# Seven quarter products for eight in two thirds of an FFN up projection

### Which function is being tuned?

```python
def conv_ffn(u, w_up, conv_w, conv_b, w_down, grid):       # u: tokens x 1024, w_up: 1024 x 5632
    h = u @ w_up
    h = dwconv3(h, conv_w, conv_b)                          # along the tokens, in rows of 64 (or 128)
    g, up = jnp.split(h, 2, axis=-1)                        # 2816 gate and 2816 up columns
    return (jax.nn.gelu(g, approximate=True) * up) @ w_down
# modulation: six vectors a layer, silu(cond) @ ada_w + ada_b
```

### What does the change do?

The FFN is worked in three parts of 6, 8 and 8 tiles. The first is made as before. In the other two each tile is one step of Strassen's scheme (a form with seven products): the weights are quartered by gate/up and by halves of the 1024 rows, the tokens' matrix by halves of its rows and of the 640 tokens, and seven products of 4 k-slices x 320 tokens replace eight. GpSimd forms the sums of the tokens' quarters once a layer (`form_sums`), the sums of the weight quarters for each tile (`weight_sums`), the low part of the gate weights and of the activation's result (`low_product`). ScalarE copies partial sums out of the bank that goes on accumulating, VectorE combines them. The buffer for the tokens' sums takes the place of the residual `uT`, which is saved to DRAM and read back. The eight steps of the fifth modulation part move from the first down projection to the value projection of the retention's first group.

```diff
-HALVES = (FT // 2 - 1, FT // 2 + 1)
+FFN_PARTS = ((0, 6), (6, 8), (14, 8))
+PLAIN = FFN_PARTS[0][1]
+SEVENS = FT - PLAIN
...
-        LAST_UNITS = (((0, 0, 4), (0, 4, 4), (0, 8, 2), (1, 0, 4), (1, 4, 4), (1, 8, 2)),
-                      ((0, 0, 4), (0, 4, 4), (0, 8, 4), (1, 4, 4), (1, 0, 4), (1, 8, 4)))
+        LAST_UNITS = (((0, 0, 4), (0, 4, 2), (1, 0, 4), (1, 4, 2)),) + (((0, 0, 4), (0, 4, 4), (1, 0, 4), (1, 4, 4)),) * 2
...
+            def weight_sums(q, before):                     # GpSimd
...
+                if q > 0:
+                    pool.wait_ge(w12_low, q)
+                link(pool.tensor_tensor(w_sum1, raw[0], raw[2], ALU.add))
+                pool.tensor_tensor(w_sum2, w_sum1, raw[3], ALU.add).then_inc(w12_ready, 1)
+                pool.wait_ge(gate_high, q + 1)
+                pool.tensor_tensor(w_low[0][:, 0:1024], ring[slot][:, 0:1024], w_high[0][:, 0:1024].bitcast(F32),
+                                   ALU.subtract).then_inc(gate_low, 1)
+                if q > 0:
+                    pool.wait_ge(w3_low, q)
+                pool.tensor_tensor(w_sum3, raw[2], raw[3], ALU.add).then_inc(w3_ready, 1)
...
+                pool.tensor_tensor(raw[2], w_sum2, raw[1], ALU.add).then_inc(w4_ready, 1)
+
+            def low_product(layer, q, n0):                  # GpSimd
+                at = q - n0
+                pool.wait_ge(acth_ready, tiles_done(layer, q))
+                pool.tensor_tensor(act_low[:, at, :], conv[:, 1, :], act_high[:, at, :].bitcast(F32), ALU.subtract
+                                   ).then_inc(act_ready, 1)
...
+                    for t in range(n0 - 2, n1 + 1):         # ScalarE, the order of a tile
+                        # w4 high(t) 1024 | up convolution(t-1) 640 | copy p6(t) 320 | gelu(t-1) 640
+                        # w1, w2 high(t+1) 1024 | copy p1(t+1) 320 | act_high(t-1) 640 | copy p7(t) 320
+                        # w3 high(t+1) 512 | gate high(t+2) 1024 | gate convolution(t) 2 x 320
...
+                    for t in range(n0 - 1, n1 + 1):         # VectorE, the order of a tile
+                        # c12(t-1) 320 | w4 low(t) 1024 | up taps(t-1) | gate x up(t-1) 640 | w1, w2 low(t+1) 1024
+                        # c22(t) 320 | c11(t+1) 320 | w3 low(t+1) 512 | gate taps(t)
...
+                    for t in range(n0 - 1, n1):             # TensorE; each product is 4 x 3 matmuls of 320 columns
+                        here, ahead = n0 <= t, t + 1 < n1
+                        if here:
+                            pe.wait_ge(w12_low, t + 1)
+                            pe.wait_ge(p1_out, t + 1)
+                            product(GATE_BANKS[t % 2], 0, 1024, sum_high[1], sum_low[1], False).then_inc(p6_full, 1)
...
+                            product(UP_BANKS[t % 2], 0, 1536, sum_high[0], sum_low[0], True).then_inc(q5_full, 1)
+                        if ahead:
+                            pe.wait_ge(gate_low, t + 2)
...
+                            product(GATE_BANKS[(t + 1) % 2], 0, 0, *u_of(U11), True).then_inc(p1_full, 1)
+                        if here:
+                            pe.wait_ge(w3_low, t + 1)
+                            pe.wait_ge(u2_out, t + 1)
+                            product(GATE_BANKS[t % 2], 1, 1024, sum_high[2], sum_low[2], False).then_inc(p7_full, 1)
+                        if ahead:
...
+                            product(SECOND_BANK, 0, 512, *u_of(U12), True).then_inc(p2_full, 1)
+                        if here:
+                            pe.wait_ge(w4_low, t + 1)
+                            pe.wait_ge(u3_out, t + 1)
+                            product(GATE_BANKS[t % 2], 1, 0, *u_of(U22), False).then_inc(c21_full, 1)
+                            pe.wait_ge(c22_ready, t + 1)
+                            product(UP_BANKS[t % 2], 1, 512, sum_high[3], sum_low[3], False).then_inc(q3_full, 1)
...
                     for c in range(2, CH):                  # retention, value projection of the first group
...
+                        for k in GAP_STEPS.get(c, ()) if led else ():
+                            gap_step(k)
```

More of the change, by code:

```diff
@@ L88, in hybrid_step @@
         xT = sb("xT", [P, KT, TOK])
-        uT = sb("uT", [P, KT, TOK])
+        with ExitStack() as place:
+            uT = sb("uT", [P, KT, TOK], place)
+        sums12 = sb("sums12", [P, 4, 4 * HALF], dt=F32R)
         common = sb("common", [P, 3 * P + 2])
@@ L212, in hybrid_step, with quarters @@
         w_low = [sb(f"w_low{s}", [P, UNIT], ffn_mem, F32R) for s in range(2)]
-        act_high = sb("act_high", [P, max(HALVES), TOK], ffn_mem, F32R)
-        act_low = sb("act_low", [P, max(HALVES), TOK], ffn_mem, F32R)
+        act_high = sb("act_high", [P, FFN_PARTS[-1][1], TOK], ffn_mem, F32R)
+        act_low = sb("act_low", [P, FFN_PARTS[-1][1], TOK], ffn_mem, F32R)
+        sums3 = sb("sums3", [P, 2, 4 * HALF], ffn_mem, F32R)
+        with ExitStack() as place:
+            pair_mem = sb("pair_mem", [P, 3 * TOK + 512], place)
+        pair_lead = sb("pair_lead", [P, 3 * TOK + 512], ffn_mem, F32R)
+        gate_half = [pair_mem[:, n * HALF:(n + 1) * HALF] for n in range(2)]
+        up_whole = [pair_mem[:, (n + 1) * TOK:(n + 2) * TOK] for n in range(2)]
+        w_sum3 = pair_mem[:, 3 * TOK:3 * TOK + 512]
+        w_sum12 = ada_mem[:, :, :].rearrange("p s m -> p (s m)")
+        w_sum2, w_sum1 = w_sum12[:, 0:512], w_sum12[:, 512:1024]
+        def quarters(flat):
+            return flat.rearrange("p (k t) -> p k t", t=HALF)
+        u_sums = [quarters(xflat[:, n * 4 * HALF:(n + 1) * 4 * HALF]) for n in range(4)]
+        u_sum1, u_sum2, u_sum3, u_sum4 = u_sums
+        U11, U12 = (slice(0, 4), slice(0, HALF)), (slice(4, 8), slice(0, HALF))
+        U21, U22 = (slice(0, 4), slice(HALF, TOK)), (slice(4, 8), slice(HALF, TOK))
+        sum_high = [quarters(sums12[:, 0, :]), quarters(sums12[:, 1, :]), quarters(sums3[:, 0, :]),
+                    u_high[:, U21[0], U21[1]]]
+        sum_low = [quarters(sums12[:, 2, :]), quarters(sums12[:, 3, :]), quarters(sums3[:, 1, :]),
+                   u_low[:, U21[0], U21[1]]]
         conv = sq
@@ L530, in _ @@
                     load_v(0)
+                    for k in range(3):
+                        load_gap(k)
                     sp.wait_ge(led_out, 2)
+                    load_gap(3)
                     swap()
+                    load_gap(4)
                     load_gates(0)
+                    for k in range(5, KT):
+                        load_gap(k)
                     load_qk(1)
@@ L560, in _, with load_half @@
                 up, down = ffn_w_up[layer], ffn_w_down[layer]
[L561 to L573, removed]
+                def load_half(q, b, n0):
+                    at = b * D_FF + (PLAIN + q % SEVENS) * P
+                    slot = q % 2
+                    if b == 0 and q < n0 + 2:
+                        sp.wait_ge(l_split[slot], splits[slot].add())
+                    elif b == 0:
+                        sp.wait_ge(gate_low, q - 1)
+                        sp.wait_ge(w4_ready, q - 1)
+                    elif q >= n0 + 2:
+                        sp.wait_ge(w4_low, q - 1)
+                    sp.dma_start(ring[slot][:, b * KT * P:(b + 1) * KT * P].rearrange("p (k m) -> p k m", k=KT),
+                                 up[:, at:at + P].rearrange("(k p) m -> p k m", p=P)
+                                 ).then_inc((gate_in, up_in)[b][slot], 16)
@@ new lines, in _ @@
+                for part, (first, tiles) in enumerate(FFN_PARTS):
+                    if part == 0:
+                        for i in range(tiles // 2 - 1):
+                            for s in range(2):
+                                sp.wait_ge(l_split[s], splits[s].add())
+                                load_ffn(s, i * 2 + (s + 2), first, up)
+                    else:
+                        n0, n1 = sevens(layer, part)
+                        for q in range(n0, n1):
+                            for b in range(2):
+                                load_half(q, b, n0)
+                    for n, (nh, k0, nk) in enumerate(LAST_UNITS[part]):
+                            if part > 0 and n < 2:
+                                sp.wait_ge(gate_low, n1 - 1 + n)
+                                sp.wait_ge(w4_low, n1 - 1 + n)
+                            else:
+                                sp.wait_ge(l_split[n % 2], splits[n % 2].add())
+                            if part == 2 and n == 2:
+                                sp.wait_ge(q5_full, n1)
+                                sp.wait_ge(x_saved, 16 * CH * (2 * layer + 1))
+                                sp.dma_start(uT[:, :, :], x_saved_dram).then_inc(x_back, 16)
@@ L578, in _ @@
                                     "(k p) m -> p k m", p=P)).then_inc(ring_full[n % 2], 16)
[L579 to L583, removed]
                 for s in range(2):
                     splits[s].add()
-                    uses[s].add(HALVES[0] + HALVES[1])
+                    uses[s].add(PLAIN)
```

(122 more changed lines are left out.)

393 lines of the change are left out of this document (297 added, 96 removed).

### What did one profiled run look like?

The page is one execution under the profiler, slowest core; times in us unless marked ns, Lnnn a source line. Parts: engine busy times, 40 slices in busy tenths (PEclk is TensorE's granted clock), DMA queues, the critical chain, the costliest instruction groups (busy, mean ns, idle before and its releaser), DMA issues.

```text
span 1894.6 us, 27239 instructions
## 1 busy us (share of the span) xinstructions
PE 1860.0 (98%) x11143; PEld 1670.9 (88%) x11143; DVE 904.8 (48%) x1682; ACT 623.4 (33%) x884; POOL 122.3 (6%) x145
## 2 busy tenths in 40 slices
PE   6999999999999999999999999999999999999998
PEld 5778987699978999888999999997788998899987
DVE  5416455665633565345442343436246563365633
ACT  4333233553311333244322222233235332233312
POOL 4101110010000000021000000000000000000002
PEclk8999999999999999999999999999999999999999
DMA  9934632723353222223222321326621322332221
GB/s 275 343 136 82 75 117 78 265 80 89 111 199 90 67 66 89 67 85 119 82 78 73 106 66 48 116 92 228 199 62 45 89 66 70 86 82 73 66 89 56
DMA packets 191971, 204.09 MB, mean 108 GB/s; under 512 B 8155, under 2 KB 157395, under 8 KB 188307
## 3 DMA queue, kind: packets, MB, share of 16 engines
q1 hardware_dynamic: 179075, 179.55, 31.4%
q0 software_dynamic: 4736, 12.66, 2.7%
q10 hardware_dynamic: 8080, 10.74, 1.7%
HBM read 190.28 MB, written 8.45 MB: 105 GB/s over the span
## 4 chain that ended last, share of the span: by engine, by line
PE 90%; DVE 5%; issue 2%; ACT 2%; DMA 1%; POOL 1%; SPq 0%; DVEq 0%; POOLq 0%
PE PJ L1963 42%; PE AT L1973 12%; PE PJ L1973 9%; PE PJ L2142 9%; PE PJ L2113 3%; PE AT L2017 2%; PE AT L1942 1%; PE AT L2337 1%; PE AT L2353 1%; PE PJ L2017 1%; DVE h_both L1351 1%; DVE uT L1334 1%; PE AT L2350 1%; PE AT L2292 1%; PE AT L2178 1%
## 5 line engine op out<-in xcount | busy, mean ns | idle before, releaser
L1963 PE MATMUL PJ<-h_both,w_high 128*128 128x320 f32 x3584 | 674.6, 310 | 0.0
L1963 PEld LDWEIGHTS PJ<-h_both,w_high 128*128 128x128 f32 x3584 | 562.4, 188 | 3.0 <-issue 1.7
L1779 DVE SCALAR_TENSOR_TENSOR sq<-PJ,cols,sq 128x127 f32<-128x127 f32 (+4 forms) x504 | 188.9, 431 | 237.4 <-ACT sq L1181 216.2
L1963 PE MATMUL PJ<-h_both,w_low 128*128 128x320 f32 x1280 | 291.8, 309 | 0.0
L1367 DVE TENSOR_TENSOR w_low<-ring,w_high 128x2048 fp32r<-128x2048 f32 (+1 forms) x64 | 142.1, 2221 | 167.4 <-ACT w_high L836 167.4
L1963 PEld LDWEIGHTS PJ<-h_both,w_low 128*128 128x128 f32 x1280 | 213.7, 188 | 0.0
L836 ACT ACTIVATE w_high<-ring 128x2048 fp32r<-128x2048 f32 (+1 forms) x64 | 118.7, 1855 | 204.9 <-PE PJ L1973 140.0
L2142 PE MATMUL PJ<-w_high,h_both 128*128 128x256 f32 (+1 forms) x672 | 160.2, 329 | 0.0
L1381 DVE TENSOR_TENSOR ring_low<-ring,w_high 128x2048 fp32r<-128x2048 f32 x37 | 84.6, 2287 | 130.6 <-ACT w_high L854 129.6
L1181 ACT ACTIVATE sq<-PJ,cols 128x640 f32<-128x640 f32 x80 | 70.9, 886 | 183.9 <-PE PJ L1963 183.9
L2142 PEld LDWEIGHTS PJ<-w_high,h_both 128*128 128x128 f32 x672 | 114.4, 190 | 15.6 <-issue 4.3
(11 more groups left out here) (331 smaller groups left out, 2654.1 us busy)
## 6 DMA issues: line engine op xcount, KB each, us to landing
ring<-in_ffn_w_up SPq DMA_DIRECT2D x88, 512.0 KB, 5.0
ring<-in_ret_w_in SPq DMA_DIRECT2D x24, 1024.0 KB, 7.7
ring<-in_ffn_w_down SPq DMA_DIRECT2D x40, 512.0 KB, 4.7
hT<-in_ada_w SPq DMA_DIRECT2D x14, 1024.0 KB, 7.2
ring<-in_ml_w_in SPq DMA_DIRECT2D x12, 1024.0 KB, 13.6
xT<-in_ada_w SPq DMA_DIRECT2D x11, 1024.0 KB, 7.0
turn<-in_ada_w SPq DMA_DIRECT2D x8, 1024.0 KB, 6.7
ring<-in_ret_w_out SPq DMA_DIRECT2D x6, 1024.0 KB, 5.0
```

The lines of the kernel that those rows point to most:

```text
L1779: ins = v.scalar_tensor_tensor(o, z, scalar, o, ALU.mult, ALU.add)
L1963: ins = pe.matmul(PJ[:, s, b, 0:HALF], w[:, at + k * step:at + k * step + P], x[:, k, b * HALF:(b + 1) * HALF], start=(k == 0 and n == 0), ...
```

### How fast was the old version?

| | |
|---|---|
| time, median of 3 runs | 1897.79 us (1896.31 to 1897.87) |
| span of the profiled execution | 1894.6 us (no other time of that execution is on record) |
| TensorE busy | 1860.0 us, 98% |
| VectorE busy | 904.8 us, 48% |
| ScalarE busy | 623.4 us, 33% |
| GpSimd busy | 122.3 us, 6% |
| share of TensorE in the chain that ended last | 90% |

### Did it help?

Slower: a run takes 2.0% more time than it did.

The changed kernel takes 1936.55 us (median of 4 runs, 1935.02 to 1937.08) against 1897.83 us: ratio 1.0205, 95% interval 1.019 to 1.0219. It is 38.7 us slower; 45.8 us faster was forecast.

What follows compares the result with a forecast made beforehand. TensorE was taken to bound the kernel where the change acts: 56.3 us of matmuls saved, less 10 us (about 7 for stretch ends, 3 for small waits), gives 46 us and 1852 us, range 1837 to 1880.

Steps and rivals of the forecast that it cites:

- All fit: Seven-product tiles: ScalarE 8.2 us, VectorE some 9.2, GpSimd 9.6 fit in 12.3 us, so steady tiles run at TensorE's pace.
- The matmul saving: Up tiles, 16 of 22 in two layers: 84 matmuls instead of 96 each, 384 fewer, 56.3 us, all on the path.
- The allowance for the ends: Four seven-product stretches: unhidden last copies and a short starting chain cost 1.5 to 2 us each, about 7 us.
- The three microseconds allowed for all small waits: Steady tiles and retention: small waits give back 3 us of the saving.
- The named way to the other side: Seven-product tiles: GpSimd and VectorE slow each other, 14.5 us a tile, 70 us back, about 1915 us; slower given 0.08.

### Why was the prediction wrong?

**Main cause.** The change gives GpSimd some 71 us of additions in each of the four seven-product stretches, and while a GpSimd instruction that reads SBUF runs, a VectorE operation with two operands in SBUF stands still until it has ended. VectorE's taps and weight splits became late, and TensorE waited for them. A stretch took 114.6 us where its 672 matmuls need 98.6. With GpSimd kept as busy (65.6 us a stretch) but only writing zeros, its order and signals unchanged, a stretch took 101.1 us and the kernel 1882.7 us instead of 1936.6. With its additions cut to 8 or 16 columns the stretch took 100.3 us and the kernel 1879.5 us.

**The step that failed: "All fit".** VectorE was reckoned at 9.2 us and GpSimd at 9.6 us a tile, each held against TensorE's 12.3 us by itself. Both sums were near: with GpSimd's additions cut away a steady tile, one in the middle of a stretch, took 12.3 us and VectorE was busy for 9.3 of it, and in the changed kernel GpSimd is busy for 9.8 us of a steady tile of 14.7. (The parts of VectorE's sum were less exact: the ten taps take 4.8 us by themselves, not 4.2, and a tile has four short operations, not five.) But the two are not independent. The two tiles, first in the changed kernel, then with the additions cut (window, length, then busy us and instructions of PE, PEld, DVE, ACT and POOL, granted clock, DMA share, GB/s):

```profile
559.50:574.17 14.67, 12.78 (x84) 12.31 (x85) 13.72 (x18) 7.90 (x12) 9.76 (x7) 1.00 0.27 71
```

```profile
550.00:562.32 12.32, 12.32 (x86) 12.32 (x86) 9.27 (x19) 8.25 (x13) 1.30 (x6) 1.00 0.32 86
```

The stretched VectorE operations, by their mean durations with and without GpSimd's reading: 64 x (1201 - 409) + 128 x (667 - 350) + 32 x (1581 - 1217) + 32 x (1355 - 1219) + 32 x (1132 - 681) ns = 122 us in four stretches, 3.8 us a tile in the mean and 4.4 in the steady tile above. With them VectorE is busy 13.7 us of its 14.7, and the waits between the engines fill the rest.

**The matmul saving was right.** 384 matmuls fewer, at 146.7 ns 56.3 us, are gone from the trace, and with GpSimd's additions cut nearly away in the stretches and in the sums of the tokens the kernel took 1857.5 us, 40 us under the kernel before. The schedule itself could run at TensorE's pace.

**The allowance for the ends was right.** 1.5 to 2 us were allowed for each stretch; undisturbed, a stretch took 100.3 us against 98.6 us of matmuls.

**A term that was left out: the sums of the tokens.** They run on GpSimd while the plain tiles run. There a weight split took 5.03 us instead of 2.29 and an activation split 3.49 us instead of 0.82, and the six plain tiles took 84.6 us instead of 73.3, 11.3 us in each layer. With these ten additions cut to a few columns as well the kernel was 22.0 us faster.

**The retention was undersized.** The three microseconds allowed for all small waits were too few there. The moved modulation steps lengthened the value projection by 10.3 us (27.8 to 38.1), of which they took 7.8 us in their old place too; and the wait for the next modulation part's weights grew from 0.7 to 4.7 us. After that wait 20 matmuls took 6.3 us instead of 4.0, at the lower granted clock. In all (2.5, 4.0 and 2.3) some 9 us, read from the traces only; no run took the move back.

The sum: -56.3 + 64.9 (four stretches, 459.3 us against 394.4 us of matmuls) + 22.6 + about 9 = +40 us; measured +38.7.

**The named way to the other side was near, in part by luck.** It put a tile at 14.5 us if the two engines slowed each other so that 512 columns cost GpSimd 2 us; a tile took 14.3 us in the mean. (The 1915 us that it gave leaves out the 7 us allowed for the ends; with them, 1852 and 70 are 1922.) It had the right pair of engines but too little weight and the wrong victim: GpSimd's additions kept about their time (1335 ns for 512 columns, 2528 for 1024), while VectorE's 189-column taps took three times theirs (1201 ns instead of 409). That the two tile lengths agree is luck.

**It could have been read beforehand.** In the trace of the kernel before, a pair of VectorE operations of 512 columns with two SBUF operands takes 1.42 us wherever it stands alone, and 2.26 us in the one place where it meets a GpSimd addition (VectorE first, GpSimd second; start us, us):

```profile
844.42 2.26 DVE L1334 SCALAR_TENSOR_TENSOR uT<-xT,end_mem,uT 128x512 f32<-128x512 f32 x2
```

```profile
843.48 1.99 POOL L632 TENSOR_TENSOR xT<-xT,row_mem 128x512 f32<-128x512 f32 x1 [4.10 <-ACT sq L793]
```

GpSimd's addition is long there too, 1.99 us against 1.30: it began during another VectorE operation of this kind, from 843.02 to 844.31.

The Trainium skill, "SBUF — State Buffer", section "Who interferes with whom", says that a VectorE instruction with two SBUF inputs contends with a GpSimd instruction that reads SBUF and not with one that only writes it, and that one with at most one SBUF input, outside the 2-port perf modes, does not contend. The traces agree on all three: 1201 ns for a 189-column tap beside additions, 409 ns beside fills, and for the 315-column tap from PSUM 537 ns in the kernel before and 535 ns beside the additions.

### What carries over to other kernels?

Before work goes to an idle GpSimd, list what VectorE does meanwhile with two SBUF operands, and look in the trace at hand for a place where such an operation overlaps a GpSimd instruction; hold the sum of both, not each alone, against the time that is there, and ask which of the two carries the chain. The sum is only a warning, no forecast. Two operations a tile were moved from GpSimd to VectorE, which does them in less than half the time when nothing disturbs it; TensorE's waits in these tiles came to 54.7 us (52.3 before the move), and the kernel became 13.7 us slower, because after its longest waits TensorE ran at the lower granted clock. In these runs VectorE operations with one operand in PSUM, and GpSimd instructions that only write, stood beside the other engine's work for nothing.

### What did the runs show that was not expected?

- The blocking goes both ways, and cutting GpSimd's instructions short moves the loss instead of removing it. In quarter pieces the 189-column tap fell from 1201 to 627 ns, while a 1024-column subtraction on GpSimd rose from 2528 to 4 x 968 = 3872 ns (four of the shortest pieces, 717 ns, would be 2868); the kernel went from 1936.6 to 1976.3 us.
- Waits of TensorE cost more than their length. The granted clock fell during the wait of 8.5 us in the plain tiles and stood at its lower level, 0.50 (1.2 of 2.4 GHz), when TensorE started again; in 3.3 us it ran 13 matmuls, later 22 in 3.0 us. Over the six tiles the same matmuls kept it busy for 76.1 us instead of 73.3. With two operations moved from GpSimd to VectorE the same happened after eleven of sixteen waits of about 2 us, and the matmuls of the four stretches took 13.7 us more. Windows of the changed kernel, the wait of 8.5 us and what followed (columns as in the two tiles above):

```profile
428.90:437.60 8.70, 0.22 (x2) 0.00 (x0) 8.57 (x8) 0.06 (x1) 5.59 (x2) 0.74 0.45 121
437.70:441.00 3.30, 3.30 (x13) 3.30 (x14) 1.88 (x6) 3.16 (x3) 0.00 (x0) 0.50 0.00 0
...
444.00:447.00 3.00, 3.00 (x22) 3.00 (x21) 3.00 (x2) 0.17 (x1) 2.69 (x1) 1.00 0.38 119
```
